# State-space heads: row sums spread by a matmul, heads alternating, step size in the values

**Profiler page.** One profiled execution on the slowest core, in us unless ns is written; L12 is line 12 of the kernel. 1 busy time (PEld: TensorE's weight loads), 2 busy tenths in 40 slices (PEclk: granted clock), 3 DMA queues, 4 the chain that ended last, 5 costly groups with the idle time before them and its releaser, 6 DMA issues.

```text
span 1395.1 us, 21339 instructions
## 1 busy us (share of the span) xinstructions
PE 1289.9 (92%) x9112; PEld 602.2 (43%) x9112; DVE 377.9 (27%) x910; ACT 250.8 (18%) x543; POOL 48.9 (4%) x81
## 2 busy tenths in 40 slices
PE   5999999968789999999999999999999999999997
PEld 2555466657678533333333333333333333333333
DVE  0214526855433221112111211121111211121112
ACT  2332212344331310101110111011100111011101
POOL 0002100051100000000000000000000000000000
PEclk9999999979989999999999999999999999999999
DMA  9464430130217699999999999999999999999994
GB/s 392 188 232 160 180 129 1 61 121 4 85 43 308 253 424 426 427 427 428 428 428 427 428 428 428 428 428 428 428 428 427 427 426 427 428 427 428 428 428 172
DMA packets 33482, 453.96 MB, mean 325 GB/s; under 512 B 3744, under 2 KB 4000, under 8 KB 4352
## 3 DMA queue, kind: packets, MB, share of 16 engines
q1 hardware_dynamic: 33408, 452.86, 77.4%
HBM read 451.79 MB, written 1.05 MB: 325 GB/s over the span
## 4 chain that ended last, share of the span: by engine, by line
PE 75%; DMA 12%; DVE 8%; ACT 2%; issue 2%; SPq 0%; DVEq 0%
PE PS L1823 72%; DMA arena<-in_moe_w_gu 10%; DMA arena<-in_ada_first 2%; PE PS L2591 1%; DVE arena L1717 1%; DVE arena L1241 1%; DVE arena L1723 1%; DVE arena L1720 1%; DMA arena<-in_ada_rest 1%; PE PS L2582 1%; DVE arena L1716 1%; PE PS L2241 0%; PE PS L1835 0%; DVE arena L1391 0%; DVE arena L1489 0%
## 5 line engine op out<-in xcount | busy, mean ns | idle before, releaser
L1823 PE MATMUL PS<-arena 128*64 128x512 f32 (+9 forms) x8762 | 1244.1, 425 | 62.1 <-DMA arena<-in_ada_first 15.5
L1823 PEld LDWEIGHTS PS<-arena 64*64 64x64 f32 (+5 forms) x8762 | 563.6, 149 | 688.9 <-issue 592.7
L1716 DVE TENSOR_SCALAR arena<-PS 128x256 f32<-128x256 f32 x64 | 38.6, 603 | 512.6 <-PE PS L1823 512.6
L1082 ACT ACTIVATE arena<-arena 128x256 f32<-128x256 f32 x64 | 26.7, 417 | 486.1 <-DVE arena L1716 486.1
L1745 DVE TENSOR_TENSOR arena<-PS,arena 128x512 f32<-128x512 f32 x32 | 22.1, 692 | 214.1 <-PE PS L1823 214.1
L1092 ACT COPY arena<-PS 128x256 f32<-128x256 f32 x32 | 11.9, 373 | 275.6 <-PE PS L2582 275.6
L2591 PE MATMUL PS<-arena 128*128 128x128 f32 x128 | 26.3, 287 | 32.2 <-DVE arena L1723 32.2
L1073 ACT ACTIVATE arena<-PS,arena 128x128 f32<-128x128 f32 x128 | 48.2, 457 | 36.9 <-PE PS L1823 36.9
L2591 PEld LDWEIGHTS PS<-arena 128*128 128x128 f32 x128 | 14.4, 142 | 58.5 <-DVE arena L1723 42.4
L1717 DVE TENSOR_SCALAR arena<-PS 128x256 f32<-128x256 f32 x64 | 39.2, 612 | 0.0
L1500 DVE COPY arena<-PS 128x384 f32<-128x384 f32 (+2 forms) x48 | 23.1, 488 | 56.4 <-PE PS L1823 56.2
(11 more groups left out here) (247 smaller groups left out, 371.1 us busy)
## 6 DMA issues: line engine op xcount, KB each, us to landing
arena<-in_moe_w_gu SPq DMA_DIRECT2D x128, 2048.0 KB, 25.4
arena<-in_moe_w_down SPq DMA_DIRECT2D x64, 2048.0 KB, 26.7
arena<-in_ada_rest SPq DMA_DIRECT2D x16, 1024.0 KB, 7.6
arena<-in_w_in SPq DMA_DIRECT2D x5, 2048.0 KB, 8.4
arena<-in_ada_first SPq DMA_DIRECT2D x4, 2048.0 KB, 14.4
arena<-in_w_out SPq DMA_DIRECT2D x4, 1024.0 KB, 5.8
arena<-in_tokens SPq DMA_DIRECT2D x1, 2048.0 KB, 20.9
arena<-in_consts SPq DMA_DIRECT2D x1, 1536.0 KB, 31.6
```

The source lines that it names most:

```text
L1082: act.activation(sgm[:, 256 * half:256 * half + 256], glu[:, 256 * half:256 * half + 256], ACT.Sigmoid, scale=ALPHA).then_inc(sig_ready, 1)
L1716: dve.tensor_scalar(by_rest(glu), of_half(0), LIMIT, None, ALU.min).then_inc(glu_ready, 1)
L1823: ins = pe.matmul(out, lhsT, rhs, start=start, stop=stop, skip_group_check=skip)
```

**Starting point.**

| | before |
|---|---|
| time, median of 3 (us) | 1395.98 |
| span of the profiled execution (us) | 1395.1 |
| TensorE matmul busy (us, share) | 1289.9 (92%) |
| VectorE busy | 377.9 (27%) |
| ScalarE busy | 250.8 (18%) |
| GpSimd busy | 48.9 (4%) |
| chain that ended last: TensorE, DMA, VectorE, ScalarE | 75%, 12%, 8%, 2% |

**Task.**

```python
a = jax.nn.sigmoid(p['rw_a0'] + la @ p['rw_a2'])
kk = split_heads(k * p['rw_kk'], RWKV_HEADS)
kk = kk * lax.rsqrt(jnp.sum(kk * kk, axis=-1, keepdims=True) + 1e-12)
k = k * (1.0 + (a - 1.0) * p['rw_ka'])
...
ssd = dict(x=xs, xdt_f=xs * dt_f[..., None], a_f=dt_f * a_neg[0][:, None],
           xdt_b=xs * dt_b[..., None], a_b=dt_b * a_neg[1][:, None], b=bm, c=cm, z=z)
...
bonus = jnp.sum(r['r'] * r['k'] * p['rw_rk'][:, None, :], axis=-1, keepdims=True) * r['v']
y = merge_heads(y_ssd + p['ssd_d'][:, None, None] * s['x']) * jax.nn.silu(s['z'])
```

**Patch.** Running sums: the sums over tokens are computed once for all heads, one head and direction to a row (`cs`, copied to `sum_rows`), and a matmul with 32 rows of the identity spreads a head's row over the partitions. Weights: only the four diagonal blocks are clamped (VectorE, adding the negated sums); ScalarE exponentiates the two others straight from PSUM with a bias. The step size is multiplied into the values (`xdt`), so that the weights are one product. Two pairs of buffers instead of one; the head products alternate between the two heads. The key products move from GpSimd to VectorE, the key squares ahead of the state's copy. The order of the work changes on all four engines.

```diff
--- round table
-    ... ("ra", 1, 1), ("rkn", 0, 1), ("rg", 1, 1) ...
+    ... ("cc", 3, 1), ("cs", 3, 1) ... ("rv", 0, 1), ("rkn", 3, 1) ...
--- GpSimd
-            R.emptied(pool, "ra")
...
-            pool.tensor_tensor(ba, ba, kk, ALU.mult).then_inc(rw_pre, 1)
...
-            pool.tensor_tensor(bon, bon, kT[:, :, L:NT], ALU.mult).then_inc(rw_pre, 1)
--- ScalarE
-            for q in range(4):
...
-                if q == 2:
...
+            def head_exponents(q):
+                R.arrived(act, f"dc{q}")
+                if q >= 2:
+                    R.arrived(act, f"yp{q - 2}")
+                for hh in range(2):
+                    h, dc = 2 * q + hh, pair(f"dc{q}")[:, 512 * hh:512 * hh + 512]
+                    act.activation(WD[:, h % 4, F_OFF], dc[:, 128:256], ACT.Exp, bias=cumc[:, 2, h:h + 1])
+                    act.activation(WD[:, h % 4, B_OFF], dc[:, 256:384], ACT.Exp, bias=cumc[:, 3, 8 + h:9 + h])
+                    R.drained(f"dc{q}", act.activation(CI[:, h % 4], dc, ACT.Exp))
+                for hh in range(2):
+                    h = 2 * q + hh
+                    R.partly(act, f"dc{q}", 3 + hh)
+                    act.activation(WD[:, h % 4, F_2:F_OFF], WD[:, h % 4, F_2:F_OFF], ACT.Exp).then_inc(E_ready, 1)
+            head_exponents(0)
+            head_exponents(1)
...
+            act.activation(lw, lw, ACT.Sigmoid).then_inc(rz_sig, 1)
+            R.arrived(act, "ra")
...
+            inverse_root(ktmp[1], ktmp[1]).then_inc(kk_norm, 1)
+            head_exponents(2)
+            R.arrived(act, "rvt")
+            R.drained("rvt", act.copy(Vt.rearrange("p a b -> p (a b)"), pair("rvt")))
             R.arrived(act, "rg")
             R.drained("rg", act.copy(rgt.rearrange("p a b -> p (a b)"), pair("rg", 512)))
-            R.arrived(act, "rvt")
-            R.drained("rvt", act.copy(Vt.rearrange("p a b -> p (a b)"), pair("rvt")))
+            head_exponents(3)
--- VectorE
+            R.arrived(dve, "xst1")
+            for d in range(2):
+                for tt in range(2):
+                    ins = dve.tensor_tensor(xdt[d][:, tt, :] ..., pair("xst1") ..., dtk ..., ALU.mult)
+            R.drained("xst1", ins)
...
             shift("rr", 0, (rT[:, 0, :], P, L), (rT[:, 1, :], P, L))
+            for c in range(2):
+                step(dve.tensor_scalar(kk[:, c, :], kT[:, c, :], B(18 + c), None, ALU.mult))
+            settle()
+            dve.tensor_tensor(ktmp[0], kk, kk, ALU.mult).then_inc(kk_sq, 1)
             shift("sg", 7, (sgT, 64, L))
...
+            def clamps(q):
+                for hh in range(2):
+                    h, dc = 2 * q + hh, pair(f"dc{q}")[:, 512 * hh:512 * hh + 512]
+                    R.partly(dve, f"dc{q}", 1 + 2 * hh)
+                    for i, (block, col) in enumerate(((F_2, cumc[:, 2, h:h + 1]), (F_3, cumc[:, 3, h:h + 1]),
+                                                      (B_2, cumc[:, 2, 8 + h:9 + h]), (B_3, cumc[:, 3, 8 + h:9 + h]))):
+                        ins = dve.tensor_scalar(WD[:, h % 4, block], dc[:, P * i:P * i + P], col, 0.0, ALU.add, ALU.min)
+                    R.drained(f"dc{q}", ins)
+            def weights(q):
+                for h in (2 * q, 2 * q + 1):
+                    dve.wait_ge(E_ready, h + 1)
+                    dve.tensor_tensor(WD[:, h % 4], WD[:, h % 4], scores[:, h // 4], ALU.mult)
+                    ci = CI[:, h % 4].rearrange("p (a b) -> p a b", a=2)
+                    dve.tensor_tensor(ci, ci, CT[:, h // 4:h // 4 + 1, :].to_broadcast([P, 2, L]), ALU.mult).then_inc(w_ready, 1)
...
+            clamps(0)
+            clamps(1)
+            weights(0)
+            decay_bias(0)
+            R.arrived(dve, "rkn")
+            R.drained("rkn", dve.tensor_scalar(ktmp[1] ..., pair("rkn"), 1e-12, None, ALU.add))
+            weights(1)
+            decay_bias(1)
+            gather_heads(0)
+            shift("rv", 4, (vT[:, 0, :], P, NT), (vT[:, 1, :], P, NT))
+            dve.wait_ge(rz_sig, 1)
+            dve.tensor_scalar(lw, lw, -DECAY, None, ALU.mult).then_inc(lw_ready, 1)
+            gather_heads(1)
+            R.emptied(dve, "ra")
+            for c in range(2):
+                run(dve.tensor_scalar(ktmp[0][:, c, :], ba[:, c, :], -1.0, B(20 + c), ALU.add, ALU.mult))
+            run(dve.scalar_tensor_tensor(out=kT, in0=ktmp[0], scalar=1.0, in1=kT, op0=ALU.add, op1=ALU.mult))
+            clamps(2)
+            clamps(3)
+            weights(2)
+            weights(3)
+            gather_heads(2)
+            dve.wait_ge(kk_norm, 1)
+            run(dve.tensor_tensor(kk, kk, ktmp[1], ALU.mult))
+            dve.tensor_tensor(ba, ba, kk, ALU.mult).then_inc(rw_pre, 1)
+            for c in range(2):
+                ins = dve.scalar_tensor_tensor(out=bon[:, c, :], in0=rT[:, c, :], scalar=B(22 + c), in1=kT[:, c, L:NT], ...)
+            ins.then_inc(rw_pre, 1)
             R.arrived(dve, "cr")
--- TensorE
+            R.claim(pe, "cs")
+            for d, (u1, u2, m1, m2, lo) in enumerate(((2, 3, C_TI, C_TI, P), (3, 2, C_ONE, C_TIB, 0))):
+                rows_of = lambda u: adt4[:, u].rearrange("p a b -> p (a b)")
+                mm(pair("cs")[0:64, 256 * d:256 * d + 256], rows_of(u1), Cb(m1, 2), stop=False)
+                ins = mm(pair("cs")[0:64, 256 * d + lo:256 * d + lo + P], rows_of(u2), Cb(m2), start=False)
+            R.filled("cs", ins)
...
             def running_sums(q):
+                for d in range(2):
+                    for hh in range(2):
+                        rows, col = slice(32 * hh, 32 * hh + 32), 32 * hh + 8 * d + 2 * q + hh
+                        at = 512 * hh + 256 * d
+                        ins = mm(pair(name)[:, at:at + 256], ident[rows, col:col + 1].to_broadcast([32, P]), sum_rows[rows, d, :])
...
             def head_pair(q):
+                pe.wait_ge(w_ready, 2 * q + 2)
...
+                for i, ((lo, hi), of) in enumerate(terms):
+                    for hh in range(2):
+                        h = 2 * q + hh
+                        ins = mm(pair(f"yp{q}")[64 * hh:64 * hh + 64, lo:hi], *of(h, slice(64 * h, 64 * h + 64)), ...)
...
 order before: sg, sums 0, state, rv 0, logits 0, sums 1, pair 0, rv 1, logits 1, sums 2, pair 1, ra, rkn, sums 3, pair 2, rg, rvt, cr, pair 3
 order after:  sums 0, sg, state, rkn, rv 0, logits 0, sums 1, pair 0, logits 1, ra, rv 1, sums 2, pair 1, rvt, rg, sums 3, cr, pair 2, pair 3
```

More of the change, by code:

```diff
@@ L325, in hybrid_block @@
         dtk = sb_.take(4, 16)
-        adt, wct, cumc = sb_.take(4, 16), sb_.take(2, 16), sb_.take(4, 16)
+        adt4, wct, cumc = sb_.take(4, 4, 16), sb_.take(2, 16), sb_.take(4, 16)
+        adt = adt4[:, :, 0, :]
         dtmp = sb_.take(3, 64)
         ea = sb_.take(16)
-        xtk, Btok = sb_.take(4, 512), sb_.take(2, 256)
+        xtk, xdt_f, Btok = sb_.take(2, 512), sb_.take(2, 512), sb_.take(2, 256)
         xw_at = sb_.at
         xw = sb_.take(2, 2, 512)
-        scF, scB = sb_.take(2, 3, P), sb_.take(2, 3, P)
+        scores = sb_.take(2, 6, P)
+        B_OFF, F_2, F_3, B_2, B_3, F_OFF = range(6)
         gs_ = Area(sb_.at, WORDS - 4096)
         Sst = sb_.take(2, 512)
-        eD, EI, CI, WD = sb_.take(2, 768), sb_.take(2, 512), sb_.take(2, 512), sb_.take(2, 768)
+        WD, CI = sb_.take(4, 6, P), sb_.take(4, 512)
+        xdt = (xdt_f, sb_.take(2, 512))
         xa = Area(xw_at, xw_at + 2048)
@@ L914, in _ @@
             act.activation(wct.rearrange("p a b -> p (a b)"), pair("cc")[:, 0:32], ACT.Exp).then_inc(ctx_w, 1)
+            R.arrived(act, "cs")
+            R.drained("cs", act.copy(sum_rows[0:64].rearrange("p a b -> p (a b)"), pair("cs", 512)[0:64]))
             R.arrived(act, "xst0")
-            R.drained("xst0", act.copy(xtk[:, 0:2, :].rearrange("p a b -> p (a b)"), pair("xst0")))
-            R.arrived(act, "xst1")
-            R.drained("xst1", act.copy(xtk[:, 2:4, :].rearrange("p a b -> p (a b)"), pair("xst1")))
+            R.drained("xst0", act.copy(xtk.rearrange("p a b -> p (a b)"), pair("xst0")))
@@ L919, in _ @@
             R.emptied(act, "gn")
             inverse_root(gsq, gsq).then_inc(gn_std, 1)
-            act.wait_ge(gla_done, 1)
-            for q in range(4):
+            def head_exponents(q):
                 R.arrived(act, f"dc{q}")
-                if q:
-                    act.wait_ge(w_ready, 2 * q)
+                if q >= 2:
+                    R.arrived(act, f"yp{q - 2}")
                 for hh in range(2):
[L928 to L932, removed]
-                if q == 2:
[L935 to L945, removed]
@@ new lines, in _ @@
+            head_exponents(0)
+            head_exponents(1)
+            R.emptied(act, "sg")
+            act.activation(sgT[0:64, :], sgT[0:64, :], ACT.Sigmoid).then_inc(gate_sig, 1)
+            R.emptied(act, "rz1")
+            act.activation(lw, lw, ACT.Sigmoid).then_inc(rz_sig, 1)
+            R.arrived(act, "ra")
+            for c in range(2):
```

(131 more changed lines are left out.)

40 lines of the change are left out of this document (6 added, 34 removed).

**Estimate beforehand.** TensorE paced the stage before; the new order hands the pace to VectorE. Followed through, delays outweigh TensorE's savings: the gated output's square ends near 307 instead of 300.5 us, some 6.5 later, giving 1402 us, range 1390 to 1409.

**Outcome.** New time over old: 1.0074, so slower.

The changed kernel took 1410.49 us (median of four runs, 1406.92 to 1411.99) against 1396.07 us for the kernel before beside it. These medians lie 14.4 us apart, a ratio of 1.0103; the ratio on record, which the argument goes by, is 1.0074 with a 95% interval of 1.0049 to 1.0100: slower by 7 to 14 us. The two differ in size, not in direction.

The account below looks back on a forecast made before the run.

Parts of the forecast that it names:

- the first half: VectorE, pair 0: both heads' clamps of pair 1 precede its weights, so the first head product starts near 260 instead of 248.5 us.
- the 7.4 us wait for the gate's eviction: TensorE's one long wait, at L949 behind ScalarE's inverse root; L949 moves ahead, so the wait goes.
- what follows the square moves alike: After the square of the gated output: all is chained to it, expert loads included, so the end moves some 6.5 us later.
- the start of the state product: Four more products of 512 and the key squares precede the shift freeing its bank; about 4 us later, net of 0.6 idle.
- three units (256 columns each) of row sums: TensorE's running sums: the price, at 0.42 us a unit, of fewer sums per pair; about 4 us saved net.
- savings elsewhere: TensorE's sums fall from six units a head pair to two or four; about 4 us net of the row sums.
- the saving by alternating the heads: TensorE's head pairs: if alternating column halves overlap, a pair of ten units halves, saving 2.1 us four times.
- the steps behind the first head product: Decay bias behind weights 1 (3 us idle on TensorE), the value shift (5.7 us) behind that, then key products.
- The key products moved from GpSimd: VectorE, behind the first head product: key products worth 5.5 us come to it from GpSimd.
- The rival named: Waits overlap better than the order reads; removed 7.4 us wait and half the TensorE savings remain: about 1386 us; faster 0.27.
- half of 8.4 and 4 us of TensorE's work: The rival's share of TensorE savings: half of 2.1 us saved four times on head pairs and about 4 us on sums.

**Why the prediction was right in direction and short in size.**

The forecast was 1402 us (1390 to 1409, 0.60 for slower): slower, because the new order of VectorE's steps hands it the pace. Slower it is, but the median, 1410.5 us, lies 1.5 us above the range; by the ratio 1.0074 it is 1406.4 us, inside it.

**The main cause is the order of the steps, VectorE's above all, against TensorE's program.** With every instruction of the changed kernel kept and only the order of its steps altered, the kernel took 0.9973 of the time before (interval 0.9958 to 0.9989) instead of 1.0074. Its state-space stage (from VectorE's products of the context values with their weights to the end of the square of the gated output) fell from 88.0 to 72.8 us; it was 76.0 us before the change. With VectorE's order for the first head pair alone mended, TensorE's 8.8 us wait ahead of that pair's product vanished and the stage fell by 6.4 us.

**Right: the first half.** It was forecast that the clamps of pair 1 ahead of the weights of pair 0 would hold the first head product back, to 260 us from 248.5. It started at 264.0 us; before the change it was 248.9. That the 7.4 us wait for the gate's eviction would go, and that this would not be enough, held too, and so did the step that what follows the square moves alike: 1094.6 us before, 1094.7 after. The square itself was forecast to end at 307 us and ended at 313.7: 4.0 of these 6.7 us had been lost at the first head product, 2.7 behind it.

**Mis-sized: the start of the state product.** About 4 us later was forecast, from VectorE's added work ahead of the gate's shift. It was 6.3 us (239.97 instead of 233.71). 1.26 us came in ahead of the stage, about the three units (256 columns each) of row sums, which were netted against savings elsewhere though they stand ahead of them. And the gate's projection itself came late, and VectorE waited 1.2 us for it: TensorE had waited 3.4 us for the PSUM pair that VectorE's new products read, and the clock fell, so that the 24 matmuls of the first sums and this projection took 7.5 us at a mean clock of 0.61. With the gate input put first, and no gap ahead, they took 4.7.

**Missed: a PSUM pair with a new owner.** The first head product was forecast at 260 us from its weights alone. The change also put the key norms into the PSUM pair of the head products, ahead of the first of them, and VectorE drains that pair only after the weights and a decay bias: 2.4 us more (261.56 to 264.0). Draining it early, with nothing else changed, brought the head product 2.2 us closer to the state product; at a lower clock behind it, none of that was left at the end of the stage.

**Missed: the clock that the gaps cost.** Every matmul was priced at full clock, 2.1 us for a head pair. With filler matmuls in the wait, which kept the clock at 1.00, pair 0 took 2.3 us from its first weight load to the next result's (266.31 to 268.63); behind the 8.8 us wait it took 3.9 us (263.98 to 267.91), and pair 2, at a granted clock of 0.50, 4.5. The next 52 matmuls (rates, second half of the value projection, sums 2, head pair 1) took 12.4 us in one run at a mean clock of 1.00 and 14.1 in the changed kernel at 0.88. The Trainium skill, TensorE: Matmul & The Clock Gate, section What's actually happening, says that the array's clock is halved by idleness and released by activity, not raised as a boost. These rows agree in part, with 1.00 in stretches without a gap and 0.50 (1.2 GHz) for a time behind the long ones, but behind the same 1.3 us wait the 52 matmuls ran at a mean of 1.00 in one run and of 0.79 or 0.88 in others.

**Right in kind, mis-sized: the saving by alternating the heads.** A pair was to halve, from ten units of 0.42 us, 4.2 us, to 2.1. From a pair's first weight load to the next result's it took 3.7 us before (248.9 to 252.6, at full clock) and 2.3 with the filler matmuls: 1.4 us saved, not 2.1, and less where the clock was low. The Trainium skill, TensorE: Matmul & The Clock Gate, Part 3 on packing small matmuls, says that tiles in different column groups run at the same time. The trace agrees in kind, with 3.7 against 2.3 us, the two heads of a pair filling different halves of the output partitions. Between the first head product and the end of the stage the changed kernel made up 1.9 us (49.7 instead of 51.6 us) although a 7.4 us wait had gone: new waits and the halved clock took the rest.

**Half right: the steps behind the first head product.** TensorE was to idle 3 us for the decay bias behind the second weights; it waited 1.3 us. The key products moved from GpSimd were priced at 5.5 us. Put back on GpSimd, they left the stage 5.2 us shorter, but 2.5 of that is clock: the same 52 matmuls took 12.4 us instead of 14.1, and the third head pair 3.7 instead of 4.5. Moving them is a lesser part of the loss.

**The rival named, that the waits would overlap better and leave 1386 us, did not happen** in this order. (By its own terms, the 7.4 us wait and half of 8.4 and 4 us of TensorE's work, it comes nearer to 1382 us.) With the order mended it did in part: 1395.88 us against 1399.7 for the kernel before on the same chip, 3.8 us faster, not 10. TensorE still waits 4.7 and 2.6 us there and runs 14.3 us of that stage at a mean clock of 0.52.

**What stays open.** How much of the loss is clock and how much is wait can't be split to a microsecond: a gain in one place moved the gaps, and with them the clock, as when the gate input was put ahead again, the state product started 3.3 us earlier and the stage was no shorter. That the key products on GpSimd again shortened the stage by 5.2 us (2.5 of it clock) while the time did not move resolvably (1.0068) is not explained beyond the 6.8 us by which the same later code varied between executions. What the new forms are worth by themselves is not shown: no run has the old forms in the mended order.

**What to carry to other kernels.**

Where two engines hand results to and fro through a few buffers, a change that lowers the work of both can lose to the order of their programs: write down, for each result, when its buffer is claimed, filled and drained on both engines, and walk it through before pricing any work. Finish the weights that the other engine needs next before starting on the next pair, and look for every earlier holder of the buffer that a moved result now shares. Price matmuls behind a gap at the halved clock as well as at the full one, since either followed the same wait here, and take a saving as real only where no new wait stands behind it.

**What the runs showed of the hardware that was not expected.**

- The granted clock is a cost that moves. Eight executions ran code that is alike after the stage and took 1094.5 to 1101.3 us for it; in the stage, the same 52 matmuls took 12.4, 14.1, 15.8 or 16.3 us at mean clocks of 1.00, 0.88, 0.79 and 0.76. They stand behind a wait of 1.3 us in the first three cases and of 3.4 us in the last, so the length of the wait does not tell them apart. A microsecond gained ahead of such a stretch can be lost in it.
- Before the change VectorE was slower beside GpSimd's key products. VectorE's group of 256-column products with a scalar, in the kernel before, first without and then with GpSimd at work (240 to 270 and 276 to 290.5 us):

```profile
L1408 DVE SCALAR_TENSOR_TENSOR arena<-arena 128x256 f32<-128x256 f32 x8 | 3.8, 480 | 0.0
```
```profile
L1408 DVE SCALAR_TENSOR_TENSOR arena<-arena 128x256 f32<-128x256 f32 x4 | 6.1, 1520 | 0.0
```

The mean of 1520 ns instead of 480 hides two kinds: two of the four took 0.47 us, the other two 2.57 us. The timeline (start, length) has the slow ones begin just after a GpSimd product (at 282.54 and 287.47 us) and end 0.3 us after it; each line of VectorE holds four products, 2.57 us of it a single one's:

```profile
282.05 2.77 POOL L733 TENSOR_TENSOR arena<-arena 128x1024 f32<-128x1024 f32 x1
282.54 3.49 DVE L1408 SCALAR_TENSOR_TENSOR arena<-arena 128x256 f32<-128x256 f32 x4
...
286.55 3.48 DVE L1408 SCALAR_TENSOR_TENSOR arena<-arena 128x256 f32<-128x256 f32 x4
...
287.39 2.36 POOL L735 TENSOR_TENSOR arena<-arena 128x1024 f32<-128x1024 f32 x1 [2.57 <-ACT arena L803]
```

The Trainium skill, SBUF — State Buffer, section SBUF: two separate sides, says that the two engines share one pair of ports as an exclusive lock, so that one blocks while the other holds it. These times agree. No wait of TensorE followed from it: the weights were ready at 290.0 us and TensorE came to them at 292.7.
